# Eight experts written out instead of a loop over pairs, a moved eviction, and constant matmuls in the layer-0 heads

**Profiler page.** One profiled execution on the slowest core, in us unless ns is written; L12 is line 12 of the kernel. 1 busy time (PEld: TensorE's weight loads), 2 busy tenths in 40 slices (PEclk: granted clock), 3 DMA queues, 4 the chain that ended last, 5 costly groups with the idle time before them and its releaser, 6 DMA issues.

```text
span 1468.8 us, 18722 instructions
## 1 busy us (share of the span) xinstructions
PE 1423.6 (97%) x7312; PEld 1195.8 (81%) x7312; DVE 1143.9 (78%) x955; ACT 957.0 (65%) x845; POOL 63.4 (4%) x96
## 2 busy tenths in 40 slices
PE   7999999999999999999999999999999999999997
PEld 7967999988877888888778888878888888888775
DVE  5895555545765888888888888878888889889996
ACT  4434443434653777877777777787787777777674
POOL 5000000003001100000000000000000000001100
PEclk9988999999999999999999999999999999999999
DMA  9611555558634899999989999999999999999980
GB/s 273 220 59 58 170 175 174 202 183 320 213 115 188 316 409 400 365 389 373 380 344 375 384 368 375 390 338 373 375 369 399 371 385 371 376 384 370 409 311 31
DMA packets 156767, 443.56 MB, mean 302 GB/s; under 512 B 7840, under 2 KB 44920, under 8 KB 156680
## 3 DMA queue, kind: packets, MB, share of 16 engines
q1 hardware_dynamic: 152040, 425.47, 76.8%
q0 software_dynamic: 4496, 16.32, 2.9%
q10 hardware_dynamic: 144, 0.52, 0.1%
HBM read 427.02 MB, written 15.27 MB: 301 GB/s over the span
## 4 chain that ended last, share of the span: by engine, by line
PE 88%; DVE 6%; ACT 3%; issue 2%; DMA 1%; SPq 0%; POOL 0%; POOLq 0%; ACTq 0%; DVEq 0%
PE bank L1915 20%; PE bank L1898 13%; PE bank L1902 13%; PE bank L1901 13%; PE bank L1571 8%; PE bank L1573 8%; PE bank L1572 8%; PE bank L1927 2%; DVE work L1114 1%; DVE w_lo L1357 1%; ACT w_hi L941 1%; DVE l_w L1051 1%; DMA ring<-in_l_w_in_dram 1%; ACT l_w L767 1%; PE bank L1866 0%
## 5 line engine op out<-in xcount | busy, mean ns | idle before, releaser
L1357 DVE TENSOR_TENSOR w_lo<-ring,w_hi 128x2048 fp32r<-128x2048 f32 x336 | 767.8, 2290 | 121.2 <-ACT w_hi L941 121.2
L941 ACT ACTIVATE w_hi<-ring 128x2048 fp32r<-128x2048 f32 x336 | 643.9, 1918 | 140.9 <-PE bank L1898 90.2
L1898 PE MATMUL bank<-w_hi,x_hi 128*128 128x512 f32 x896 | 355.0, 396 | 9.9 <-issue 6.7
L1902 PE MATMUL bank<-w_hi,x_lo 128*128 128x512 f32 x896 | 349.5, 390 | 0.0
L1901 PE MATMUL bank<-w_lo,x_hi 128*128 128x512 f32 x896 | 348.9, 389 | 0.0
L1051 DVE TENSOR_TENSOR l_w<-ring,l_w 128x2048 fp32r<-128x2048 f32 x62 | 142.0, 2291 | 113.8 <-ACT l_w L767 113.6
L1898 PEld LDWEIGHTS bank<-w_hi,x_hi 128*128 128x128 f32 x896 | 168.3, 188 | 43.2 <-DVE w_lo L1357 5.7
L1901 PEld LDWEIGHTS bank<-w_lo,x_hi 128*128 128x128 f32 x896 | 168.5, 188 | 38.4 <-issue 5.6
L1902 PEld LDWEIGHTS bank<-w_hi,x_lo 128*128 128x128 f32 x896 | 168.2, 188 | 36.0
L767 ACT ACTIVATE l_w<-ring 128x2048 fp32r<-128x2048 f32 x62 | 118.5, 1913 | 67.0 <-PE bank L1571 54.7
L1571 PE MATMUL bank<-n_hi,l_w 128*128 128x256 f32 x544 | 153.1, 281 | 2.5 <-DVE n_lo L1043 1.8
(11 more groups left out here) (311 smaller groups left out, 1268.1 us busy)
## 6 DMA issues: line engine op xcount, KB each, us to landing
ring<-in_l_e_gate_dram SPq DMA_DIRECT2D x56, 2048.0 KB, 9.9
ring<-in_l_e_up_dram SPq DMA_DIRECT2D x56, 2048.0 KB, 9.9
ring<-in_l_e_down_dram SPq DMA_DIRECT2D x56, 2048.0 KB, 10.3
ring<-in_l_w_in_dram SPq DMA_DIRECT2D x12, 1024.0 KB, 8.6
ring<-in_l_w_gate_dram SPq DMA_DIRECT2D x11, 1024.0 KB, 5.2
ring<-in_l_w_up_dram SPq DMA_DIRECT2D x11, 1024.0 KB, 7.8
ring<-in_l_w_in_dram SPq DMA_DIRECT2D x5, 2048.0 KB, 10.0
ring<-in_l_w_down_dram SPq DMA_DIRECT2D x5, 2048.0 KB, 7.8
```

The costliest lines, as they stand in the source:

```text
L941: act.activation(split_view(w_hi, u), unit_view(s, u), ACT.Copy).then_inc(hi_ready, 1)
L1357: dve.tensor_tensor(split_view(w_lo, u), unit_view(s, u), split_view(w_hi, u).bitcast(F32), ALU.subtract).then_inc(lo_ready, 1)
L1898: last = pe.matmul(o, x_hi[:, k, :], w[0][:, kk, :], start=(k == 0), stop=False)
L1902: last = pe.matmul(o, x_lo[:, k, :], w[0][:, kk, :], start=False, stop=(k == KD - 1))
```

**Timings so far.**

| | us |
|---|---|
| median of 3 runs | 1471.09 (1470.92 to 1477.88) |
| profiled execution | 1470.46 |
| its span | 1468.8 |
| TensorE matmul busy | 1423.6 (97%) |
| VectorE busy | 1143.9 (78%) |
| ScalarE busy | 957.0 (65%) |

**Reference program.**

```python
def forgetting_attention(q, k, v, log_f):      # 8 heads x 64, 128-query blocks
    ...
        logits = logits + (c_blk[..., :, None] - c[..., None, :])
        logits = jnp.where(key_pos[None, :] <= q_pos[:, None], logits, -jnp.inf)
        p = jax.nn.softmax(logits, axis=-1)
        return jnp.einsum("bhqk,bhkd->bhqd", p.astype(v.dtype), v)

def even_mixer(h, w_in, b_f, dw_w, dw_b, cln_g, cln_b, w_out):
    ...
    u = a * jax.nn.sigmoid(gate)
    u = causal_depthwise_conv(u, dw_w, dw_b)   # width 31, 512 channels
    u = jax.nn.silu(layer_norm(u, cln_g, cln_b))
    return jnp.concatenate([att, u], axis=-1) @ w_out

def swiglu(h, w_gate, w_up, w_down):
    return (jax.nn.silu(h @ w_gate) * (h @ w_up)) @ w_down

def moe_swiglu(h, router, e_gate, e_up, e_down):   # experts: 1024 -> 3584 -> 1024
    logits = (h @ router).astype(jnp.float32)
    top_vals, top_idx = lax.top_k(logits, TOP_K)   # top 2 of 8
    gates = jax.nn.softmax(top_vals, axis=-1)
    ...
    for e in range(N_EXPERTS):
        y = y + combine[..., e:e + 1] * swiglu(h, e_gate[e], e_up[e], e_down[e])
    return y
```

**Change tried.** In the first round (`r is None`) `all_experts` calls the expert eight times with constant numbers, on every engine. In further rounds the loop now holds experts 2i+1 and 2i+2, with the first ahead of it and the last behind it. ScalarE's eviction of an expert's sums is now in the next expert, behind the split of its unit 2 and ahead of that of unit 3; the last expert evicts its own. On TensorE, iterations 1 to 6 of the layer-0 heads get 3 or 9 matmuls of constants (128x128) into bank 3, behind the scores and ahead of the turned probabilities.

```diff
@@ all_experts
             base = 0 if r is None else r * (NE // 2)
+            if r is None:
+                for e in range(NE):
+                    expert(r, e // 2, e % 2, e, e == NE - 1)
+                return
+            expert(r, base, 0, 0, False)
             with engine.Fori(0, NE // 2 - 1) as i:
-                for q in range(2):
-                    expert(r, i if r is None else base + i, q, i * 2 + q, False)
-            for q in range(2):
-                expert(r, base + (NE // 2 - 1), q, NE - 2 + q, q == 1)
+                for q in (1, 2):
+                    expert(r, base + i + q // 2, q % 2, i * 2 + q, False)
+            expert(r, base + (NE // 2 - 1), 1, NE - 1, True)
@@ ScalarE
+            def evict_outputs(pair, q):
+
+                act.wait_ge(ysum_done, passed(pair, q, 1, 1))
+                act.wait_ge(ye_stored, passed(pair, q, 16, 16))
+                act.activation(ye[0:CAP, 0:512], ps[2][0:CAP, :], ACT.Copy).then_inc(ye_left, 1)
+                act.activation(ye[0:CAP, 512:1024], ps[3][0:CAP, :], ACT.Copy).then_inc(ye_right, 1)
+
             def expert(r, pair, q, e, final):
+                first_of_round = type(e) is int and e == 0
                 for u in range(2 * NT):
                     if u + SPLITS - 1 < 2 * NT or not final:
                         hi_expert(pair, q, u + SPLITS - 1)
+                    if u == 0 and not first_of_round:
+                        evict_outputs(pair - (1 - q), 1 - q)
...
-                act.wait_ge(ysum_done, passed(pair, q, 1, 1))
-                act.wait_ge(ye_stored, passed(pair, q, 16, 16))
-                act.activation(ye[0:CAP, 0:512], ps[2][0:CAP, :], ACT.Copy).then_inc(ye_left, 1)
-                act.activation(ye[0:CAP, 512:1024], ps[3][0:CAP, :], ACT.Copy).then_inc(ye_right, 1)
+                if final:
+                    evict_outputs(pair, q)
@@ TensorE, layer-0 heads, i in range(H + 2)
                     last.then_inc(ln_mean, 1)
+                if 1 <= i < 7:
+                    keep_busy(3 if i < 4 else 9, 3)
                 if 1 <= i <= H:
                     turn_probs(i - 1)
```

**Predicted.** The prediction took TensorE to set the time in the experts, with weight transfers limiting the gain. From 1471.1 us it subtracted 8 us for the experts and 2.5 us for the heads: 1460.6 us, range 1456 to 1465.

**Outcome.** Faster: a run takes 0.82% less time than it did.

The changed kernel took 1461.39 us (median, 1460.43 to 1462.99), the kernel before 1471.09 us; the ratio is 0.9918, 95% interval [0.9903, 0.9933]. The ratio goes by the means; the medians alone give 0.9934, since two of the five executions of the kernel before took 1476.06 and 1477.88 us. The profiled execution of the changed kernel has a span of 1458.7 us, 10.1 us less than the one before.

A forecast was written before the change was run, and what follows sets the result against it.

The forecast's parts named there:

- TensorE sets the time of the experts and a jump costs it idle time: Experts: TensorE busy for all of one expert's 119.60 us; 6.7 us idle before the first gate matmuls, waiting for nothing.
- The forecast took 8 us: Experts written out: 8 of the 9.5 us that the loop costs at its edges counted as gained.
- the whole excess of the edges: Expert loop's edges: 3.9 us after a jump back plus 5.6 us over the last four experts, 9.5 us as loop cost.
- the price of a jump is the loop's own: Experts: the 9.5 us read as what the loop costs; written out, no jump is left, gaining 8 us.
- other engines at the edge matter little: Expert edges: 6.7 of 9.5 us are TensorE idle time; the rest lies in unsplit weights that come late behind it.
- the moved eviction brings earlier splits: Experts: eviction moves behind the next expert's first split, so weights are split sooner; no separate size given.
- DMA or the larger program could limit: Experts: weight transfers at DMA 0.98 limit the gain; in the strongest other way, instruction fetching beside them helps give 1474 us.
- the clock holds: Layer-0 heads: added matmuls hold TensorE at full clock, given six chances in ten.
- where the forecast had 4: Layer-0 heads at full clock: the piece from 109.63 us and the channel means give 4 us in all.
- at most 1: Layer-0 heads 1 to 3: added matmuls may cost up to 1 us, as TensorE is just keeping up with VectorE.
- fall into waits as forecast: Layer-0 heads 4 to 6: added matmuls fall into waits for the exponentials.
- the forecast's 2.5 us: Layer-0 heads: gain counted as 2.5 us, with six chances in ten that the clock holds.

**Why the prediction was right, and where it was not.**

**The time.** Forecast were 1460.6 us with a range of 1456 to 1465 and a chance of 0.80 for faster by over 0.5%; measured were 1461.39 us, 0.8% faster by the means and 0.7% by the medians. The main cause is the loop's edges in the experts: TensorE stood there without instructions, and the experts gave 8.3 us of the 10.1 us by which the span fell. The layer-0 heads gave 2.7 us, of which 1.7 us show at the start of the experts.

**That TensorE sets the time of the experts and a jump costs it idle time: right.** From the first gate matmul to the last eviction it was 966.7 us before and 958.4 us after. 6.7 us of idle time that waited for nothing had stood at two edges, and after the change none. The forecast took 8 us. That the engine lacked instructions, and not data, follows from three things. The long stop of 2.7 us stands between a weight load and its own matmul, where the program has no wait. The low parts that the waits ahead of it ask for were there at 731.23 us, 4 us before the engine went on. And a packet of the instruction queue starts within 0.4 us of each long stop's beginning, 2.4 to 2.6 us before its end. The Trainium skill (Runtime: NRT & Kernel Launch, Instruction fetch mechanics) says that an engine's instructions are fetched ahead in sequence, in blocks of 256, and that a jump to a place outside the blocks at hand must fetch that block first. The traces agree: a packet has 16 KB, one comes per about 254 weight loads and matmuls of straight code, and the stops stand behind the two jumps back and nowhere in the experts written out.

**That the whole excess of the edges is the price of the jump, and stands before the first gate matmul: missed.** The forecast read 9.5 us as what the loop costs, 6.7 of them as idle time before the first gate matmuls and the rest as weights split late behind it. 5.2 of the 6.7 us (2.68 + 2.48) stand behind 12 gate matmuls. Of the other 2.8 us, waits for low parts of weights ahead of the gate products show only 1.7 - 1.2 = 0.5, and 1.6 were never the loop's: the last four experts still take 480.0 us written out, against the 4 x 119.6 = 478.4 that the forecast compared with.

**That the price of a jump is the loop's own: missed.** Of the 8.3 us gained, 4.5 to 4.7 us came from where the loop's code happened to lie. With the constant matmuls alone, and the loop untouched, the experts took 962.2 us. With only 144 idle instructions put at TensorE's start they took 962.0 us, and both long stops (2.7 and 2.5 us) were gone, although the clock in the heads fell as before. With the code moved by 256 instructions in all the long stops were back and the experts took 968.1 us. So the constant matmuls paid twice: their 144 instructions moved the loop, and alone they made the kernel faster by the ratio 0.9939 [0.9922, 0.9956]. The sum came out near the measured time since writing the experts out removes both kinds of stop, whichever part of the change is given the credit. But the 8 us were a reading of this loop at its old place: at the new place writing out gave 3.8. The experts written out without the constant matmuls were not run.

**That other engines at the edge matter little: mostly missed.** The forecast put late weights behind the jump's idle time. At the place that the code has behind the constant matmuls the loop costs 962.2 - 958.4 = 3.8 us in all. With the loop kept on TensorE alone it was 2.8 us, and with the loop kept on all engines but TensorE 3.1 us, in which TensorE waited for low parts of weights, late by 1.25 us at each of two edges. There ScalarE evicts (1.2 us) and, behind a jump, loads its table again (1.28 us) before it splits. The two overlap, so writing out only one side gains 0.7 to 1.0 us of the 3.8.

**That the moved eviction brings earlier splits: nothing of it shows.** With everything written out and the eviction put back at the end of each expert the experts took 958.5 us against 958.4, and the kernel 1461.56 us. Two half tiles are split ahead at each edge, and without the table load that is enough.

**That DMA or the larger program could limit: neither did.** The experts run at a DMA share of 0.98 and 119.60 us each, and TensorE waited for no transfer of data. Written out, the kernel moved 61 instruction packets on q8 in the whole execution where it had moved 65.

**The heads: right that the clock holds and in the sum, mis-sized in both terms.** The constant matmuls kept the granted clock at 1.00 (2.4 GHz) from 95 to 115 us, where it had been 0.71 and then 0.50 (1.2 GHz). The Trainium skill (TensorE: Matmul & The Clock Gate, Part 1) says that the low clock is the default and activity lifts it; the trace agrees. From the scores of head 4 to the end of the channel means the kernel before took 118.16 - 96.09 = 22.1 us and the changed one 115.44 - 97.81 = 17.6 us, 4.4 us less, where the forecast had 4. But the scores of head 4 began 97.81 - 96.09 = 1.7 us later, where the forecast allowed at most 1: each matmul of constants is two records of 0.11 us, so three of them take 0.67 us, and the three heads ahead have 2.0 us of them. The nine of heads 4 to 6 did not fall into waits as forecast, but lead the chain. The chain of the changed kernel there:

```profile
103.25 0.63 PE bank L1665 x2
103.88 0.31 PE bank L1668
104.19 0.13 PE bank L1669
104.32 2.01 PE bank L1512 x18
106.33 0.33 PE bank L1677 x3
...
113.70 1.74 PE bank L1707 x8
```

The 2.01 us at 104.32 are the nine constant matmuls, and TensorE work stands on both sides of them. Even so a head takes 4.7 us (107.27 - 102.58) with the next one's scores, and the channel means 1.74 us where they had taken 3.43. The net is 126.11 - 123.39 = 2.7 us at the start of the output projection; the forecast's 2.5 us was 4 us weighed with six chances in ten, so it is near by two errors that cancel.

**What stays open.** Of the 2.7 us only 1.7 reach the experts. From the start of the output projection to the first gate matmul it was 363.2 us before and 364.2 us after, and 363.8 to 366.7 us in the four other kernels that have the constant matmuls and no added waits. Single executions differ there by more than the 1.0 us in question, so these traces do not tell whether the change has a part in it. Nor does any profile show all of the 9.2 us between the medians of the kernel with the constant matmuls alone and the kernel before: 6.4 us are seen.

**What to carry to other kernels.**

On an engine that sets the time, look behind each jump back for idle time ahead of an instruction that waits for nothing, and for a packet of the instruction queue in it; expect such stops to come and go by microseconds when code is added or removed anywhere ahead of the loop on that engine; before an edit is credited or blamed for such a difference, compare the stretch of the loop by itself, and move the code alone by as many instructions. Here writing out the loop paid in full only with all the engines that meet at its edge written out: 3.8 us, against 0.7 to 1.0 us for one side. Matmuls of constants that hold the clock should be priced by their records, and kept off the stretch in which TensorE leads anyway.

**What the runs showed of the hardware.**

- The place of a loop in TensorE's code changes the cost of its jump. At each of two edges a stop of 2.7 and 2.5 us, 25 instructions behind the jump, was gone with 144 instructions more ahead of the loop, and back, at 2.2 and 2.4 us, ahead of the same instruction with 256 more.
- The instructions' own transfers show in the DMA view. Within 0.4 us of the beginning of each of the four long stops in these two kernels a packet of 16 KB starts on the instruction queue, and TensorE goes on 2.4 to 2.6 us later; in straight code one comes per 28 us and TensorE does not stop.
- A stop for instructions can cost the clock as well: in one execution the granted clock was 0.51 from 738.5 to 741 us, behind such a stop, and the experts took 1.4 us longer than in the kernel before, whose stops are about as long.
- Waits that are already fulfilled are not free: 144 such instructions at TensorE's start brought the first matmul from 8.2 to 17.3 us, 112 of them to 13.9 us, which is 0.11 us for each of the 32 between the two.
